# A gMLP and attention trunk with expert retrieval on eight cores: first query made transposed, biases preset, odd cores skipping earlier

### What is the reference?

```python
def gmlp_mixer(h, w_in, b_in, ln_g, ln_b, w_s, b_s, w_out, b_out):
    z = gelu(h @ w_in + b_in)                     # 1024 -> 6144
    u, v = split(z, 2)
    v = layernorm(v, ln_g, ln_b)
    sv = einsum('gij,bnjgc->bnigc', masked(w_s), v) + b_s
    return (u * sv) @ w_out + b_out               # 3072 -> 1024

def peer_ffn(h, w_query, b_query, sub_keys, u_table, v_table):
    q = (h @ w_query + b_query).reshape(T, 8, 2, 128)
    scores = einsum('thpn', q, sub_keys)          # 8 heads, 2 x 128 keys
    # top 16 of each half, top 16 of their 256 sums -> 16 experts a head
    # 128 experts a token: gelu(h . u_e) * gate_e * v_e, summed

x = x + gmlp_mixer(rmsnorm(x));  x = x + peer_ffn(rmsnorm(x))      # layer 0
x = x + swa_attention(rmsnorm(x));  x = x + peer_ffn(rmsnorm(x))   # layer 1
return rmsnorm(x)
```

### What does the change do?

- The first 10 chunks instead of 18 are loaded on every core; from the 11th on they come in pairs, which the odd cores skip. GpSimd clears the 8 slots, makes the pair indices itself, and waits for chunk 6 before the first pair. The pair with chunks 88 and 89 is issued ahead of the layer's gathers.
- For v groups 2 to 5 ScalarE writes the bias into the PSUM bank before the group, from broadcast rows, and the products accumulate on it; the two bias products of such a group go. The output bias is added to x at v chunk 14 instead of by two products.
- The query of unit 0 is made transposed, scaled on VectorE by a row of 1/rms that a product spreads, and its bias enters the scores by products. Half of the normalised x (`normed(1)`) is moved behind that scaling. Query 1 is made after the first scores.
- The last gathers' halves go in the order u0, u1, v0, u2, v1, v2. The Exp table of layer 1 is loaded after the first copy of the query. Small extra products run in layer 1's slots 56 to 60.

```diff
-FIRST = RAW
+FIRST = 10
+PAIRS_AFTER = 6
+WARM_END = 8
+PRESET = 2
+OUT_BIAS_AT = 14
...
+            for g in range(PRESET, V_GROUPS):
+                sp.dma_start(bias_bc[:, g - PRESET, :], a["bias_rows"][ROW_V + g].partition_broadcast(P)).then_inc(
+                    bias_bc_in, DONE)
+            sp.wait_ge(ssq_done, HALVES)
+            for half in range(HALVES):
+                sp.dma_start(h[:, half_cut(half)], a["bias_rows"][ROW_OUT + half].partition_broadcast(P)).then_inc(
+                    out_bias_in, DONE)
...
                 for i, s in enumerate(slots):
                     n = SLOT0[layer] + s
                     pool.wait_ge(slot_done, n - UV + 1)
                     pool.indirect_dma_start(uv[:, n % UV, 0:D], None, rows, bass.IndirectOffsetOnAxis(
                         expert_uv[:, i, 0:1], 0), bounds_check=2 * EXPERTS - 1, oob_is_err=False).then_inc(last_u_in[i], DONE)
...
+                    if i:
+                        v_half(i - 1)
+                v_half(SPLIT - 1)
...
+            pool.memset(raw[:, FIRST:RAW, :], 0.0).then_inc(pool_cleared, 1)
+            pool.wait_ge(pair_at_in, DONE)
+            nc.gpsimd.tensor_copy(pair_row[:], pair_at[:]).then_inc(pair_row_done, 1)
             pool.wait_ge(pair_row_done, 1)
+            pool.wait_ge(pool_cleared, 1)
+            pool.wait_ge(raw_in[PAIRS_AFTER], DONE)
             for k in range(PAIRS_EARLY):
                 pair(k)
+
+            pair(PAIRS_EARLY)
...
+            def preset_v(g):
+
+                bank = 4 + 2 * (g % 2)
+                act.wait_ge(v_gelu, 2 * (g - 1))
+                nc.scalar.activation(ps[:, bank, :], bias_bc[:, g - PRESET, :], ACT.Copy)
+                for j in range(2):
+                    rows = slice(j * EXT, (j + 1) * EXT)
+                    ins = nc.scalar.activation(ps[rows, bank + 1, 0:V_PIECE],
+                                               bias_bc[rows, g - PRESET, j * V_PIECE:(j + 1) * V_PIECE], ACT.Copy)
+                ins.then_inc(bias_set, 1)
...
-            query_out(0)
-            query_turned(0)
             query_out(1)
             query_turned(1)
...
-            nc.scalar.preload_act_table(ACT.Exp)
...
             own_query_out(0)
+            nc.scalar.preload_act_table(ACT.Exp)
             act.wait_ge(rstd_done, N_FFN1 + 1)
...
+                if i == OUT_BIAS_AT:
+                    dve.wait_ge(out_bias_in, HALVES * DONE)
+                    seq.add(nc.vector.tensor_tensor(x[:], x[:], h[:], ALU.add))
...
+            normed(0)
+            dve.wait_ge(qT_mm, 1)
+            seq.add(nc.vector.tensor_copy(rstd_row[:], ps[:, 2, 0:P]))
+            seq.wait()
+            dve.wait_ge(pe_done, AT_Q[0] + PER_HEAD)
+            for m in range(2):
+                nc.vector.tensor_tensor(qT[:, 0, m, :], ps[:, 4, m * P:(m + 1) * P], rstd_row[:], ALU.mult).then_inc(
+                    qT_done, 1)
+            normed(1)
...
+            def turned_product(c):
+
+                n, i = AT_Q[0] + c // HALF_BLOCKS, c % HALF_BLOCKS
+                if i == 0:
+                    chunk_in(pe, n)
+                for m in range(2):
+                    at_col = i * HEAD_COLS + m * P
+                    mm = nc.tensor.matmul(ps[:, 4, m * P:(m + 1) * P], raw[:, n % RAW, at_col:at_col + P], hT[:, c, :],
+                                          start=c == 0 and m == 0, stop=c == DC - 1, skip_group_check=True)
+                if i == HALF_BLOCKS - 1:
+                    mm.then_inc(pe_done, 1)
...
+            def rstd_rows():
+
+                pe.wait_ge(diag_rstd_done, 2)
+                nc.tensor.matmul(ps[:, 2, 0:P], ones[:].broadcast_to([P, P]), rstd_diag[:], start=True, stop=True,
+                                 skip_group_check=True).then_inc(qT_mm, 1)
+
+            def bias_scores():
+
+                pe.wait_ge(keys_in, DONE)
+                pe.wait_ge(const_in, CONSTS * DONE)
+                for m in range(2):
+                    nc.tensor.matmul(ps[:, 0, m * KEYS:(m + 1) * KEYS], q_bias[:, 0, m:m + 1].broadcast_to([P, P]),
+                                     keys[:, m, :], start=m == 0, stop=False, skip_group_check=True)
+
+            def first_scores():
+
+                for m in range(2):
+                    pe.wait_ge(qT_done, m + 1)
+                    mm = nc.tensor.matmul(ps[:, 0, m * KEYS:(m + 1) * KEYS], qT[:, 0, m, :], keys[:, m, :], start=False,
+                                          stop=True, skip_group_check=True)
+                mm.then_inc(score_mm, 1)
+
             def query_product(u, c):
 
...
+                    elif SLOTS[1] - WARM_END <= s < SLOTS[1] - SPLIT:
+                        keep_busy(1 + (s == SLOTS[1] - SPLIT - 1))
...
-                    if q == PER_GROUP - 1:
+                    if q == PER_GROUP - 1 and g < PRESET:
                         mm = ext_bias(g, bank)
...
-                if g >= 2:
-
-                    pe.wait_ge(v_gelu, 2 * (g - 1))
+                if g >= PRESET:
+
+                    pe.wait_ge(bias_set, g - PRESET + 1)
...
-                add_bias(ps[:, bank, :], ROW_V + g)
+                if g < PRESET:
+                    add_bias(ps[:, bank, :], ROW_V + g, stop=False)
...
-            for half in range(HALVES):
-                add_bias(ps[:, ACC + half, :], ROW_OUT + half, start=True)
...
-                query_product(0, c)
-
-            query_product(1, 0)
-            query_turn(0)
-            query_product(1, 1)
-            query_score(0)
-            for c in range(2, DC):
+                if c == DC - 2:
+                    rstd_rows()
+                turned_product(c)
+            bias_scores()
+            first_scores()
+            for c in range(DC):
                 query_product(1, c)
```

More of the change, by code:

```diff
@@ L215, in build @@
         diag = take("diag", [P, DIAGS, P])
+        rstd_row = diag[:, 0, :]
         bias_hl = take("bias_hl", [P, HALF], F32R)
@@ L273, in build @@
         g0 = region(9 * KB)
+        bias_bc, = within(g0, g0 + 9 * KB, ("bias_bc", [P, V_GROUPS - PRESET, HALF], F32))
         gb, = within(g0, g0 + 9 * KB, ("gb", [P, GB, 2, GROUP_DIM], F32))
@@ L324, in build @@
         win_done = sem("win_done")
+        pool_cleared = sem("pool_cleared")
+        out_bias_in = sem("out_bias_in")
+        bias_bc_in = sem("bias_bc_in")
+        bias_set = sem("bias_set")
         first_piece_mm = sem("first_piece_mm")
@@ L410, in _ @@
             sp.dma_start(gain[:], a["ffn0"].partition_broadcast(P)).then_inc(gain_in, DONE)
+            sp.wait_ge(bias_set, V_GROUPS - PRESET)
             for i, g in enumerate(GROUP_ORDER):
@@ L441, in gather_halves, with v_half @@
                 slots = range(SLOTS[layer] - SPLIT, SLOTS[layer])
+                def v_half(i):
+                    n = SLOT0[layer] + slots[i]
+                    pool.indirect_dma_start(uv[:, n % UV, D:2 * D], None, rows, bass.IndirectOffsetOnAxis(
+                        expert_uv[:, i, 1:2], 0), bounds_check=2 * EXPERTS - 1, oob_is_err=False).then_inc(uv_in[n % UV], DONE)
                 for i, s in enumerate(slots):
@@ L458, in pair @@
                     pool.wait_ge(lo_done, held + 1)
-                else:
+                elif held >= 0:
                     pool.wait_ge(pe_done, held + 1)
@@ L498, in _ @@
             gather_halves(0)
-            for k in range(PAIRS_EARLY, PAIRS_IN):
+            for k in range(PAIRS_EARLY + 1, PAIRS_IN):
                 pair(k)
@@ L637, in _ @@
                     gelu_v(i // PER_GROUP - 1)
+                    if i == PER_GROUP:
+                        act.wait_ge(bias_bc_in, (V_GROUPS - PRESET) * DONE)
+                    if i // PER_GROUP + 1 < V_GROUPS:
+                        preset_v(i // PER_GROUP + 1)
             for i in range(PER_GROUP * V_GROUPS):
@@ L768, in xT_gain, with evict_hT_lo @@
                     gain_cols[:, 0, blocks].unsqueeze(2).broadcast_to([P, HALF_BLOCKS, P]), ALU.mult))
+            def evict_hT_lo(half):
+                dve.wait_ge(hT_hi_done, half + 1)
+                blocks = slice(half * HALF_BLOCKS, (half + 1) * HALF_BLOCKS)
+                nc.vector.tensor_tensor(hT_lo[:, blocks, :], xT[:, blocks, :], hT_hi[:, blocks, :].bitcast(F32),
+                                        ALU.subtract).then_inc(hT_lo_done, 1)
             def scale_xT(half):
@@ L775, in scale_xT @@
                     ps[:, 3, 0:P].unsqueeze(1).broadcast_to([P, HALF_BLOCKS, P]), ALU.mult).then_inc(xT_done, 1)
[L777 to L781, removed]
             def evict_hT(k, n_tr, half):
@@ L978, in _ @@
                                     ALU.subtract).then_inc(bias_lo_done, 1)
-            dve.wait_ge(pair_at_in, DONE)
-            nc.vector.tensor_copy(pair_row[:], pair_at[:]).then_inc(pair_row_done, 1)
             def turn_ext():
@@ L1082, in _, with normed @@
             dve.wait_ge(gain_in, DONE)
-            for half in range(HALVES):
+            def normed(half):
```

(40 more changed lines are left out.)

### What does the profiler show before the change?

The page is one execution under the profiler, slowest core; times in us unless marked ns, Lnnn a source line. Parts: engine busy times, 40 slices in busy tenths (PEclk is TensorE's granted clock), DMA queues, the critical chain, the costliest instruction groups (busy, mean ns, idle before and its releaser), DMA issues.

```text
span 716.0 us, 7082 instructions; the slowest of 8 cores (655.1 to 716.0 us)
## 1 busy us (share of the span) xinstructions
PE 586.6 (82%) x2104; PEld 282.6 (39%) x2104; DVE 524.4 (73%) x1233; ACT 200.8 (28%) x437; POOL 304.9 (43%) x259
## 2 busy tenths in 40 slices
PE   7999999994999999687777878878995776666666
PEld 4677777773555544232222222222553231110111
DVE  6575799977968787786969687666236879787564
ACT  4655687643131303020020202001222030202001
POOL 0122443324544455364544535446224456646340
PEclk9999999997999999999999999999998796857665
DMA  8999899988999999999999999999988999999994
GB/s 252 342 359 403 330 358 332 331 303 286 425 421 420 422 422 419 423 421 421 422 421 421 422 420 422 422 419 418 420 341 309 427 418 423 420 421 422 420 421 193
DMA packets 43749, 277.68 MB, mean 388 GB/s; under 512 B 5760, under 2 KB 6272, under 8 KB 12864
## 3 DMA queue, kind: packets, MB, share of 16 engines
q0 software_dynamic: 36224, 257.18, 88.4%
q1 hardware_dynamic: 7488, 20.07, 8.3%
HBM read 276.97 MB, written 0.26 MB: 387 GB/s over the span
## 4 chain that ended last, share of the span: by engine, by line
DMA 33%; PE 30%; DVE 21%; issue 9%; ACT 3%; POOL 2%; SPq 1%; DVEq 0%; POOLq 0%; ACTq 0%
DMA uv<-experts,expert 27%; PE ps L1341 7%; DVE gain L926 6%; PE ps L1197 3%; PE ps L1168 3%; DMA raw<-pairs,pair_row 3%; PE ps L1170 3%; PE ps L1169 3%; PE ps L1232 2%; PE ps L1347 2%; DVE w_lo L751 2%; DMA uv<-experts,expert_uv 2%; DMA raw<-stream 2%; DVE diag L947 2%; PE ps L1279 2%
## 5 line engine op out<-in xcount | busy, mean ns | idle before, releaser
L484 POOL DMA_INDIRECT uv<-experts,expert x186 | 227.3, 1222 | 239.4 <-PE ps L1341 138.3
L1341 PE MATMUL ps<-uv,diag 128*128 128x512 f32 x512 | 247.2, 613 | 57.7 <-DVE diag L947 55.8
L926 DVE CUSTOM_DVE_ANT_0 gain<-uv,h_sb 128x1024 f32<-128x1024 f32 x192 | 234.5, 1221 | 53.6 <-DMA uv<-experts,expert 53.2
L1341 PEld LDWEIGHTS ps<-uv,diag 128*128 128x128 f32 x512 | 90.0, 190 | 197.3 <-DVE diag L947 129.4
L575 ACT ACTIVATE act_v<-dot 128x1 f32<-128x1 f32 x192 | 38.8, 202 | 358.6 <-DVE dot L926 358.4
L1347 PE MATMUL ps<-uv,diag 128*64 128x512 f32 x256 | 98.0, 865 | 50.0 <-DVE diag L947 48.3
L462 POOL DMA_INDIRECT raw<-pairs,pair_row x53 | 63.2, 1193 | 140.1 <-PE ps L1197 55.6
L751 DVE TENSOR_TENSOR w_lo<-raw,w_hi 128x1024 fp32r<-128x1024 f32 x72 | 85.2, 1218 | 27.2 <-ACT w_hi L523 26.5
L523 ACT ACTIVATE w_hi<-raw 128x1024 fp32r<-128x1024 f32 x72 | 75.4, 1059 | 26.7 <-PE ps L1170 19.2
L947 DVE TENSOR_SCALAR diag<-ident,act_v,gate 128x128 f32<-128x128 f32 x128 | 45.0, 351 | 34.0 <-ACT act_v L575 34.0
L1347 PEld LDWEIGHTS ps<-uv,diag 128*64 128x64 f32 x256 | 16.4, 172 | 126.2 <-DVE diag L947 120.5
(11 more groups left out here) (225 smaller groups left out, 550.5 us busy)
## 6 DMA issues: line engine op xcount, KB each, us to landing
raw<-stream SPq DMA_DIRECT2D x18, 512.0 KB, 15.0
gb<-ln_gb SPq DMA_DIRECT2D x8, 384.0 KB, 7.4
uv<-experts,expert POOLq DMA_INDIRECT x186, 16.4
keys<-keys SPq DMA_DIRECT2D x2, 1024.0 KB, 9.2
raw<-pairs,pair_row POOLq DMA_INDIRECT x53, 9.4
ws_rows<-ws_rows SPq DMA_DIRECT2D x1, 768.0 KB, 24.0
x_sb<-x_win SPq DMA_DIRECT2D x1, 512.0 KB, 4.0
ws<-ws SPq DMA_DIRECT2D x1, 512.0 KB, 14.7
```

Source lines behind the costliest of these rows:

```text
L484: pool.indirect_dma_start(uv[:, n % UV, :], None, a[f"experts{layer}"], bass.IndirectOffsetOnAxis(expert[:, s:s + 1], 0), bounds_check=EXP ...
L926: nc.vector.tensor_tensor_reduce(gain[:], uv[:, r, 0:D], h[:], 1.0, 0.0, ALU.mult, ALU.add, dot[:, s:s + 1]).then_inc(dot_done, 1)
L1341: mm = nc.tensor.matmul(ps[:, ACC + half, :], diag[:, at_diag, :], uv[:, r, D + half * HALF:D + (half + 1) * HALF], start=s == 0, stop=last)
```

### What were the times without the change?

| | |
|---|---|
| time before, median of 3 runs | 718.07 us (717.94 to 718.24) |
| the profiled execution, its own time and its span | 717.74 us, 716.0 us (core 6) |
| spans of the even cores 0, 2, 4, 6 | 712.6, 713.1, 715.0, 716.0 us |
| spans of the odd cores 1, 3, 5, 7 | 661.4, 658.3, 655.4, 655.1 us |
| PE, DVE, ACT, POOL busy | 586.6, 524.4, 200.8, 304.9 us |
| 0 to 20 us: PE busy, DMA rate | 15.19 us, 259 GB/s |
| 40 to 80 us (v): PE busy, DVE busy | 40.00 us, 26.74 us |
| 100 to 120 us (u): PE busy, DVE busy | 18.77 us, 18.11 us |
| 160 to 170 us: DMA share, rate | 0.75, 188 GB/s |
| 230 to 500 us (experts, layer 0): DMA share, rate | 1.01, 421 GB/s |
| 640 to 700 us: PE clock granted, DMA rate | 0.67, 421 GB/s |

### What was expected?

Four limits were taken to rule, among them TensorE in the v stage and DMA at 421 GB/s in the expert stage. Terms: 2.9 + 1.4 + 2.2 + 1.2 + 0.9 = 8.6 us, giving 709.5 us, between 706.0 and 713.0.

### What happened to the run time?

About level: a run takes 0.29% less time than it did.

| | before | changed |
|---|---|---|
| median of 20 runs each | 718.08 us | 716.87 us |
| ratio to before, 95% interval | | 0.9971 [0.9960, 0.9981] |
| profiled execution, its own time | 717.74 us | 716.97 us |
| spans of cores 0, 2, 4, 6 | 712.6, 713.1, 715.0, 716.0 us | 714.4, 709.7, 714.1, 712.7 us |

What follows compares the result with a forecast made beforehand.

Steps and rivals of the forecast that it cites:

- four presets of the bias in PSUM save 2.6 us of bias products in the v stage: V stage, TensorE without a gap: presets remove four window bias products of 0.23 us and four extension ones of 0.43 us.
- the strongest way to end slower: Clearing and broadcasts delay chunks, ScalarE is late on presets; v and u stages lose 10 us, about 720 us; slower: 0.02.
- the output bias saves 0.3 us: Output bias products taken from TensorE: perhaps 0.3 us more, counted with the v stage's 2.6 us as 2.9 us.
- unit 0's query, 1.4 us: Unit 0's query to its top-k: turn, eviction and query 1's first product go; 1.4 us of 2.1 us saved.
- a pair of chunks out of the bound stage, 2.2 us: Expert stage, bound by DMA: a 1 MB pair moves to idle time, worth up to 2.5 us, counted as 2.2 us.
- the table load, 1.2 us: Layer 1: the table load of 1.28 us leaves the chain, counted as 1.2 us.
- the end, reordered halves and extra products, 0.9 us: Very end of the kernel: reordered halves and extra products take perhaps 0.9 us off the last accumulations.

### Why was the prediction wrong?

The direction was right, the size was not: 8.6 us were forecast and about 2.1 came (ratio 0.9971). The step that failed is the saving of 2.6 us in the v stage (the first layer's products that make v): that stage ended 1.4 us later instead.

**The main cause.** The four bias broadcasts that feed the presets were issued behind the tenth chunk and landed late, because from 28 us on GpSimd's transfers of chunk pairs took most of the DMA engines' time (84.3% to 16.5% in 30 to 36 us on core 0). On core 0 ScalarE waited 4.93 us for them; TensorE waited 1.3 to 3.8 us for ScalarE, by core. With the pairs held back until the broadcasts were in, these landed at 29.9 to 32.4 us instead of 34.4 to 36.7, which shows what delayed them; the kernel gained little by it (ratio 0.9965 [0.9941, 0.9990]), as then the pairs' own chunks came late. With the broadcasts issued two chunks earlier and nothing else changed, they landed at 26.2 to 27.5 us, the kernel saved 4.2 us instead of 2.1 (ratio to before 0.9941 [0.9919, 0.9963] instead of 0.9971 [0.9960, 0.9981]), and the first u product started 3.4 us earlier in its trace. With the presets taken out altogether it took 714.06 us (0.9950 [0.9930, 0.9971]) and the first u product started 1.2 us earlier: as they stood, the presets cost more than the bias products that they replace. The timed intervals still overlap; the even cores' mean span over the runs, 711.1 us against 712.3, says the same as the traces. ScalarE's wait was for all four broadcasts, while the first preset needs one; what a wait for that one alone would have given was not tried.

**Step: four presets of the bias in PSUM save 2.6 us of bias products in the v stage, as ScalarE has room.** This one failed. (A v group is four weight chunks; groups 2 to 5 got the presets.) The price of the products was right: v groups 3 to 5 take 27.80 us instead of 29.77, 0.66 us each. The room on ScalarE was also there. What was not asked is when the presets' data lands. Group 2 began 2.1 us later than before and took 1.25 us longer instead of 0.66 less, and so the u stage began 1.4 us later instead of 2.6 earlier. These 4.0 us are over half of the miss. The extra length of group 2 has two sources. On cores 0 and 4, behind waits of 3.3 and 3.8 us, TensorE came back at the lower of its two clock levels, 1.2 instead of 2.4 GHz (granted 0.57 and 0.50 on the mean of 4 us, products 0.43 us apart instead of 0.23). On cores 2 and 6, behind waits of 1.3 and 2.5 us, the clock stayed at 1.00, but TensorE waited another 1.2 and 1.3 us for splits, as those of chunks 9 to 12 stood behind the preset in ScalarE's order. With the wait filled by spare products the clock stayed at 1.00 on all four cores, and group 2 took 9.6 us on two cores but still 11.0 on the other two, which waited for splits.

**Step: the strongest way to end slower, by late chunks and late presets.** It named ScalarE late on the presets and the new broadcasts, but had the broadcasts delay chunks and not arrive late themselves, and gave it all 10 us and almost no chance. Only the presets' part came, at 4.0 us. The chunks from number 10 on were in time: without presets the split of chunk 10 began at 32.5 to 33.8 us, as before the change (31.9 to 33.7).

**Step: the output bias saves 0.3 us.** It saved nothing that can be seen: from the first u product to the last weight's split it is 76.29 us, before 76.33. Two products were taken from TensorE in a stretch where VectorE's splits set the pace.

**Step: unit 0's query, 1.4 us.** The mechanism was right, the size a little off: 1.1 us (14.31 to 13.20 us between the last split and the top-k). The half of the normalised x that was moved behind the scaling takes 0.63 us and ends last before the top-k.

**Step: a pair of chunks out of the bound stage, 2.2 us.** The size failed. The chain of waits showed 20.00 us of DMA up to the key and value products, and this was read as if the products waited for all that a pair's transfer takes. That entry runs from the issue to the landing; on each even core TensorE stopped once for the pair, for 0.5 us by its products and 0.9 us by their weight load. With the pair alone moved on the kernel before, the stage got 1.0 us shorter, and then TensorE's own products set it. The whole kernel took 717.11 us, ratio 0.9988 [0.9969, 1.0007].

**Step: the table load, 1.2 us.** The load of 1.28 us did leave the chain, but the query products of the same stage ended only 0.6 us before the load did, so ScalarE's copy of the query could begin only that much earlier: TensorE's wait for that copy fell from 1.1 to 0.6 us.

**Step: the end, reordered halves and extra products, 0.9 us.** About right: 0.7 us (9.16 to 8.43 us from the last dot product). The order of the halves and the extra products were not tried apart. The halves, reordered in layer 0 too, most likely also gave 0.5 us at the end of its experts, which the prediction had not counted: from the last dot product to the attention's query it is 14.5 us instead of 15.0, and with the pair alone moved early it stayed 15.0.

**What is left over.** On the two traces the attention was 0.7 us longer on the mean than in the kernel without presets, through stretches at a lower clock at 520 to 525 us (0.80 and 0.66 on cores 0 and 6), and layer 0's experts took 0.6 us longer than in the kernel before. Five further kernels, each with one edit and all with the earlier pair, also lie 0.25 to 0.7 us above the kernel before there. Whether that is scatter or belongs to the earlier pair stays open.

The Trainium skill bears on two of these points. "DMA: Bandwidth & Descriptors", section "Queues, rings and completion order", states that a DMA engine goes round between the queues that have work, a packet at a time; a packet there is a bundle, typically of 9 to 17 descriptors. The trace agrees in direction, though what it counts are single pieces and not such bundles: in 28 to 32 us on core 4, 138 pieces of 2 KB went out beside 130 of 8 KB, and they took 84 and 309 ns each at the median. "TensorE: Matmul & The Clock Gate", section "Part 1: The HAM clock gate", states that the throttled level is the default and that activity lifts it. The trace of core 0 agrees: busy 0.78 of 4 us, then a granted clock of 0.57, then 1.00.

### What carries over to other kernels?

When work is moved to an idle engine, price the arrival of its data as well: find the queue it is issued on, what stands in front of it there, and which other queue is about to start. A wait that one early item puts into an in-order engine also holds all that stands behind it, here four weight splits, and a TensorE that has stood idle can come back at the lower clock. Count, too, what a wait is for: one that asks for the full count of four transfers ends with the last of them. In a chain of waits a DMA entry is its whole flight from issue to landing; what a shorter or earlier transfer can give is about the stop that it leaves in the work of the engine that waited (here 20.00 us of flight, a stop of 0.5 us in the products and 0.9 us in their weight loads, and 1.0 us gained), and no more than the distance to whatever would have ended next.

### What did the runs show of the hardware?

- Two queues that both had work moved numbers of pieces of the same order, though the pieces differed fourfold in size: in 28 to 32 us of the changed kernel 208, 149, 138 and 130 of 2 KB beside 146, 160, 130 and 165 of 8 KB on cores 0, 2, 4 and 6. So the queue of 2 KB pieces had 27.7% of the engines' time in these 4 us on core 0, against 94.2% in the same 4 us with the other queue held back.
- A wait of 3.3 us on TensorE, core 0, was followed by 4 us at a granted clock of 0.57, one of 3.8 us on core 4 by 0.50; behind waits of 1.3 and 2.5 us on cores 2 and 6 it stayed at 1.00. The length of a wait alone did not decide it: with the pairs held back, the clock fell behind a wait of 2.5 us on core 2 (0.63 in 42 to 46 us) and stayed at 1.00 behind one of 2.7 us on core 6.
- With 2.85 us of spare products in the place of the wait the clock stayed at 1.00 on core 0, though TensorE was busy only 2.85 of the next 4 us.
